# Hybrid attention and mixture-of-experts block on one core: memory attention ordered by head pair, first expert item's transposes moved ahead of the gates' transposes, constant products in routing's waits, overflow rows in two parts, two loads moved to the end

**Profiler page.** How to read it: one execution, slowest core, us unless ns; L and a number is a source line. 1 busy time by engine, 2 the same in 40 slices (tenths; PEclk the granted TensorE clock), 3 DMA queues, 4 the chain that set the end, 5 groups by cost and what they waited for, 6 DMA issues and landing times.

```text
span 1642.7 us, 27022 instructions
## 1 busy us (share of the span) xinstructions
PE 1610.9 (98%) x10105; PEld 1369.7 (83%) x10105; DVE 1080.2 (66%) x1189; ACT 839.6 (51%) x846; POOL 118.3 (7%) x214
## 2 busy tenths in 40 slices
PE   7999999999999999999999999999999999999997
PEld 6878879886888888888888888888888888888885
DVE  4243664434478777677777767777777777777776
ACT  5264675332335455555545555454554545555554
POOL 0011200000000010001000100000010000001000
PEclk9999999999979999999999999999999999999999
DMA  6111162322579999999999999999999999999993
GB/s 214 52 52 52 54 229 103 106 103 103 212 252 308 381 372 374 358 374 373 361 376 373 374 376 361 373 368 367 377 368 368 380 355 375 359 383 382 354 377 120
DMA packets 134662, 476.32 MB, mean 290 GB/s; under 512 B 10305, under 2 KB 10370, under 8 KB 134594
## 3 DMA queue, kind: packets, MB, share of 16 engines
q1 hardware_dynamic: 125906, 449.31, 73.3%
q0 software_dynamic: 7056, 24.78, 6.3%
q10 hardware_dynamic: 1664, 1.74, 0.4%
HBM read 457.31 MB, written 18.48 MB: 290 GB/s over the span
## 4 chain that ended last, share of the span: by engine, by line
PE 97%; ACT 2%; DVE 1%; issue 0%; DMA 0%; POOL 0%; DVEq 0%; ACTq 0%
PE psum L1097 24%; PE psum L1124 22%; PE psum L1156 22%; PE psum L673 16%; PE psum L730 1%; PE psum L889 1%; PE psum L1083 1%; PE psum L1091 1%; PE psum L847 1%; PE psum L975 1%; PE psum L995 1%; PE psum L835 1%; PE psum L860 1%; PE psum L692 0%; PE psum L1014 0%; PE psum L1207 0%
## 5 line engine op out<-in xcount | busy, mean ns | idle before, releaser
L1097 PEld LDWEIGHTS psum<-MIX,ring 128*128 128x128 f32 x4096 | 776.2, 191 | 101.6 <-DVE MIX L2213 2.0
L1097 PE MATMUL psum<-MIX,ring 128*128 128x96 f32 x4096 | 727.0, 260 | 1.7 <-DVE MIX L2213 1.7
L2172 DVE TENSOR_TENSOR ring_split<-ring,w_hi_a 128x2048 fp32r<-128x2048 f32 x64 | 146.4, 2288 | 85.0 <-ACT w_hi_a L1544 84.9
L1124 PE MATMUL psum<-ring_split,xs_hi 128*96 128x512 f32 x512 | 199.4, 435 | 0.0
L2184 DVE TENSOR_TENSOR ring_split<-ring,w_hi_x 128x2048 fp32r<-128x2048 f32 x62 | 141.8, 2288 | 84.8 <-ACT w_hi_x L1555 84.8
L1156 PE MATMUL psum<-ring_split,act_hi 128*96 128x512 f32 x508 | 196.8, 435 | 0.0
L2172 DVE TENSOR_TENSOR ring_split<-ring,w_hi_x 128x2048 fp32r<-128x2048 f32 x64 | 146.4, 2288 | 71.9 <-ACT w_hi_x L1544 71.8
L2184 DVE TENSOR_TENSOR ring_split<-ring,w_hi_a 128x2048 fp32r<-128x2048 f32 x62 | 141.6, 2283 | 0.0
L673 PE MATMUL psum<-ring_split,H_hi 128*128 128x512 f32 (+1 forms) x448 | 132.8, 381 | 0.3 <-DVE VGb L1776 0.3
L1544 ACT ACTIVATE w_hi_a<-ring 128x2048 fp32r<-128x2048 f32 x62 | 117.7, 1898 | 22.3 <-DMA ring<-in_w_gu 22.3
L1572 ACT ACTIVATE xs_hi<-MIX 128x768 fp32r<-128x768 f32 x32 | 27.0, 845 | 190.9 <-DVE MIX L2199 189.3
(11 more groups left out here) (331 smaller groups left out, 2685.2 us busy)
## 6 DMA issues: line engine op xcount, KB each, us to landing
ring<-in_w_gu SPq DMA_DIRECT2D x256, 1024.0 KB, 10.2
ring<-in_w_down SPq DMA_DIRECT2D x128, 1024.0 KB, 12.2
ring<-in_w_in SPq DMA_DIRECT2D x5, 2048.0 KB, 8.9
X<-in_x SPq DMA_DIRECT2D x8, 512.0 KB, 8.4
ring<-in_w_out SPq DMA_DIRECT2D x2, 2048.0 KB, 8.4
ring<-in_w_mk SPq DMA_DIRECT2D x2, 2048.0 KB, 7.7
ring<-in_w_mv SPq DMA_DIRECT2D x2, 2048.0 KB, 7.8
ring<-in_w_mq SPq DMA_DIRECT2D x2, 2048.0 KB, 7.7
```

Source lines behind the costliest of these rows:

```text
L1097: return mm(psum[:, dst, q * C:(q + 1) * C], lhsT=gate_w(k // 2)[:, k % 2, f * P:(f + 1) * P], rhs=xsT[:, k, :], start=k == 0 and q == 0, ...
L1124: x_last = mm(psum[0:C, L0 + half, :], lhsT=rows_, rhs=cols_, start=k == 0 and n == 0, stop=k == KT - 1 and n == 2, skip_group_check=True)
L2172: v.tensor_tensor(lin_lo(c), lin_w(c), chunk_hi(c).bitcast(F32), ALU.subtract)\
```

**Old kernel.**

| | before |
|---|---|
| time, median of 3 (lowest to highest) | 1642.72 us (1641.79 to 1644.39) |
| time of the profiled execution | 1644.48 us |
| its span | 1642.7 us |
| PE busy | 1610.9 us (98%) |
| DVE busy | 1080.2 us (66%) |
| ACT busy | 839.6 us (51%) |
| granted PE clock, mean | 0.989 |
| chain that ended last | PE 97%, ACT 2%, DVE 1% |

**Task.**

```python
# SEQ 512, D_MODEL 1024, MEM_LEN 256, MEM_HEADS 4, MEM_HD 256, 32 experts, top 4, D_EXPERT 1024, float32
def memory_cross_attention(hq, m, w_mq, w_mk, w_mv, w_mo):
    q, k, v = hq @ w_mq, m @ w_mk, m @ w_mv            # split into 4 heads
    s = einsum('bthd,bmhd->bhtm', q, k) * MEM_HD ** -0.5
    p = softmax(s)
    return einsum('bhtm,bmhd->bthd', p, v) @ w_mo

def moe_ffn(h, ...):
    logits = h @ w_router + b_router
    top_vals, top_idx = top_k(logits, 4)
    gates = softmax(top_vals)
    # each chosen (token, expert): gu = x @ w_gu[e] + b_gu[e]; gate, lin = halves of gu
    # act = (clip(lin) + 1) * gate * sigmoid(1.702 * gate);  y = act @ w_down[e] + b_down[e], times its gate
# layer: x += mixer(x);  x += memory_cross_attention(...);  x += moe_ffn(...);  y = RMSNorm(x) * g_final
```

**Change tried.**

- Memory attention: the scores go through all four tiles of head pair 0 and then of pair 1; the softmax is normalized by tile and pair. The transposes of the probabilities and the products with the values are ordered by `ATTEND`.
- Routing: PE computes products of constants (`keep_clock`) that nobody reads: three ahead of the last rank, five ahead of the last part of the table, five ahead of each half of the gates.
- First item: its transposes stand ahead of those of the gates and no longer wait for the table's bank; its first gate blocks read `xs_next`, after the first half of it is written.
- Overflow: `overflow_rows` is split into picks and rows with other DVE work between; the overflow products on PE (16) move from between items 0 and 1 into item 1, and `overflow_out` moves behind `lin_lo_part(1, 3)`.
- The loads of `bias_rows` and `g_fin` move to the end, on SP's queue.

```diff
+ATTEND = [("pT", 0), ("pT", 1), ("oc", 0), ("pT", 2), ("pT", 3), ("oc", 1), ("oc", 2), ("oc", 3)]
...
@@ SP
             for c in range(2, 4):
                 load_down(0, c)
-            sp.dma_start(bias_rows, b_down[0]).then_inc(s_bd, 16)
...
                 sp.dma_start(lin_w(c), down_rows(d, c)).then_inc(s_m[8 + c], 16)
+            sp.dma_start(bias_rows, b_down[0]).then_inc(s_bd, 16)
+            sp.dma_start(g_fin, g_final.rearrange("(a d) -> a d", a=1).broadcast_to([P, D])).then_inc(s_gfin, 16)
...
@@ PE
-            for i in range(TT):
-                for hp in range(2):
+            for hp in range(2):
+                for i in range(TT):
                     b = begin(("sc", i, hp))
...
-            pe.wait_ge(s_prob, TT)
-            for h in range(MEM_HEADS):
-                for mt in range(MT_):
-                    b = begin(("pT", h, mt))
...
+            for stage, h in ATTEND:
+                if stage == "pT":
+                    pe.wait_ge(s_prob, TT * (h // 2 + 1))
                     for mt in range(MT_):
+                        b = begin(("pT", h, mt))
+                        for i in range(TT):
+                            last = nc.tensor.transpose(b[:, i * P:(i + 1) * P],
+                                                       probs[:, i, h, mt * P:(mt + 1) * P], ident[:, :])
+                        done(last)
+                else:
+                    for mt in range(MT_):
+                        wait_emptied(pe, ("pT", h, mt))
+                    for dt in range(2):
+                        b = begin(("oc", h, dt))
...
+            def keep_clock(n):
+                for _ in range(n):
+                    mm(psum[:, 2, 0:P], lhsT=ones[:, :], rhs=ident[:, :], start=True, stop=True)
...
@@ PE, route_ranks
+                if i == TT - 1:
+                    wait_emptied(pe, ("y2", TT - 1, 1))
+                    keep_clock(3)
                 pe.wait_ge(s_picks, i + 1)
...
@@ PE, route_table
+                if i == TT - 1:
+                    keep_clock(5)
                 pe.wait_ge(s_onehot, i + 1)
...
@@ PE, route_gates
                 for i in range(TT):
+                    if i % 2 == 0:
+                        keep_clock(5)
                     pe.wait_ge(s_gatee, i + 1)
...
             def lin_and_gate(t):
                 if first:
-                    pe.wait_ge(s_xs, 1)
+                    pe.wait_ge(s_xhalf, 1)
...
                     for pos in range(8):
-                        gate_block(G0, pos // 4, pos % 4, pos % 4)
-                        g1_last = gate_block(G1, pos // 4, 4 + pos % 4, pos % 4)
+                        gate_block(G0, pos // 4, pos % 4, pos % 4, xs_next)
+                        g1_last = gate_block(G1, pos // 4, 4 + pos % 4, pos % 4, xs_next)
...
+                    if c == 2 and isinstance(t, int) and t == 1:
+                        pe.wait_ge(s_xnext, 2)
+                        pe.wait_ge(s_over, 1)
+                        for n in range(16):
+                            last = mm(psum[0:C, Y0, 0:3 * MORE], lhsT=over_slot[:, n, :], rhs=over_rhs[:, n, :],
+                                      start=n == 0, stop=n == 15)
+                        last.then_inc(s_overt, 1)
...
             pe.sem_inc(s_dused, 4)
-            wait_emptied(pe, ("table",))
             item_transpose(0)
+            route_gates_T()
             lin_and_gate(0)
-            pe.wait_ge(s_xnext, 2)
-            pe.wait_ge(s_over, 1)
-            for n in range(16):
-                last = mm(psum[0:C, Y0, 0:3 * MORE], lhsT=over_slot[:, n, :], rhs=over_rhs[:, n, :],
-                          start=n == 0, stop=n == 15)
-            last.then_inc(s_overt, 1)
             lin_transpose(0)
...
@@ ACT
-            split_chunk_hi("mo1")
-            for h in range(MEM_HEADS):
+            for stage, h in ATTEND:
+                if stage == "pT":
+                    wait_filled(act, ("pT", h, 1))
+                    took(("pT", h, 1), go(probsT[:, h, 1, :], bank(("pT", h, 1)), ACT.Copy))
+                    if h == 3:
+                        split_chunk_hi("mo1")
+                    continue
...
             xT_hi(0)
-            act.dma_start(g_fin, g_final.rearrange("(a d) -> a d", a=1).broadcast_to([P, D]))\
-                .then_inc(s_gfin, 16)
...
@@ DVE
+            def normalize(i, hp):
+                wait_emptied(dve, ("sc", i, hp))
+                c = 4 * i + 2 * hp
+                ch.link(v.reciprocal(row_sum[:, c:c + 2], row_sum[:, c:c + 2]))
+                v.tensor_tensor(probs[:, i, 2 * hp:2 * hp + 2, :], probs[:, i, 2 * hp:2 * hp + 2, :],
+                                row_sum[:, c:c + 2].unsqueeze(2).broadcast_to([P, 2, M]),
                                 ALU.mult).then_inc(s_prob, 1)
...
+            groups = [(i, hp) for hp in range(2) for i in range(TT)]
+            for n in range(2 * TT):
+                score_max(*groups[n])
+                if n > 0:
+                    normalize(*groups[n - 1])
+            normalize(TT - 1, 1)
...
             overflow()
-            overflow_rows()
+            lin_lo_part(1, 0)
+            overflow_picks()
             xT_next(1, 6)
-            lin_lo_part(1, 0)
+            lin_lo_part(1, 1)
             st = Steps(0)
             bias(st, 0)
-            lin_lo_part(1, 1)
             xT_place(1)
+            gate_in(st, 0, 0)
             xT_lo(1)
-            gate_in(st, 0, 0)
-            overflow_out()
+            overflow_rows()
             lin_in(st, 0)
             activate(st, 0, 0)
             a_lo(0, 0)
...
             gate_in(st, 0, 1)
             lin_lo_part(1, 3)
+            overflow_out()
             activate(st, 0, 1)
             down_lo_part(1, 0)
             a_lo(0, 1)
```

More of the change, by code:

```diff
@@ L138, in plan_banks @@
         plan.add(("qm", j), "act" if j % 2 else "dve")
-    for i in range(TT):
-        for hp in range(2):
+    for hp in range(2):
+        for i in range(TT):
             plan.add(("sc", i, hp), "act")
-    for h in range(MEM_HEADS):
-        for mt in range(MT_):
-            plan.add(("pT", h, mt), "act" if mt else "dve")
-    for h in range(MEM_HEADS):
-        for dt in range(2):
-            plan.add(("oc", h, dt), "dve")
+    for step in ATTEND:
+        for part in range(2):
+            plan.add(step + (part,), "act" if step[0] == "pT" and part else "dve")
     most = tuple(range(7))
@@ L434, in build @@
         s_xnext = sem("next_xT_ready")
+        s_xhalf = sem("first_xT_half_ready")
         s_xhi = sem("xT_hi_ready")
@@ L977, in _ @@
                     done(last)
-            pe.wait_ge(s_prob, TT)
-            for h in range(MEM_HEADS):
-                for mt in range(MT_):
-                    b = begin(("pT", h, mt))
[L982 to L985, removed]
             for name in (("vm", 1, 0), ("vm", 1, 1)):
                 wait_emptied(pe, name)
[L988 to L992, removed]
-                    for mt in range(MT_):
[L994 to L997, removed]
+            for stage, h in ATTEND:
+                if stage == "pT":
+                    pe.wait_ge(s_prob, TT * (h // 2 + 1))
+                    for mt in range(MT_):
+                        b = begin(("pT", h, mt))
+                        for i in range(TT):
+                            last = nc.tensor.transpose(b[:, i * P:(i + 1) * P],
[6 more added lines that the diff above has]
+                        b = begin(("oc", h, dt))
+                        for mt in range(MT_):
+                            o = h * 256 + dt * P
+                            last = mm(b, lhsT=vm[:, mt, o:o + P], rhs=probsT[:, h, mt, :],
+                                      start=mt == 0, stop=mt == 1)
+                        done(last)
+            def keep_clock(n):
+                for _ in range(n):
+                    mm(psum[:, 2, 0:P], lhsT=ones[:, :], rhs=ident[:, :], start=True, stop=True)
             def route_transpose(i):
@@ L1070, in _, with route_gates_T @@
             route_gates()
[L1071 to L1074, removed]
+            def route_gates_T():
+                b = begin(("gatesT",))
+                for i in range(TT):
+                    last = mm(b[C:P, i * P:(i + 1) * P], lhsT=gate_e[:, i, :], rhs=ident[:, :],
+                              start=True, stop=True)
+                done(last)
             G0, G1, L0, T0, Y0 = 0, 1, 2, 4, 6
@@ L1093, in lin_transpose, with gate_block @@
                 last.then_inc(s_lt, 1)
-            def gate_block(dst, k, f, q):
+            def gate_block(dst, k, f, q, x=xsT):
                 return mm(psum[:, dst, q * C:(q + 1) * C], lhsT=gate_w(k // 2)[:, k % 2, f * P:(f + 1) * P],
-                          rhs=xsT[:, k, :], start=k == 0 and q == 0, stop=k == KT - 1,
+                          rhs=x[:, k, :], start=k == 0 and q == 0, stop=k == KT - 1,
                           skip_group_check=True)
@@ L1469, in _ @@
                     split_chunk_hi("mo0")
-            for i in range(TT):
```

(38 more changed lines are left out.)

**After the run.** The edit hardly moved the run time (-0.23%).

| | before | after |
|---|---|---|
| time, median of 13 runs each (lowest to highest) | 1642.54 us (1638.30 to 1645.82) | 1638.26 us (1636.89 to 1641.02) |
| ratio to before, 95% interval | | 0.9977 (0.9969 to 0.9984) |
| time of the profiled execution | 1644.48 us | 1637.05 us |
| its span | 1642.7 us | 1635.3 us |
| granted PE clock, mean | 0.989 | 0.997 |

The change made the kernel faster, by 4.3 us between the medians and by 0.23% by the ratio, which is estimated from all runs. The pair of profiled executions differs by 7.4 us, because the one of before was slower than its median and the one of after faster than its own. The profiles show where the time went, and the medians how much it is as a rule.

A forecast was written before the change was run, and what follows sets the result against it. The prediction took PE to bound the kernel, with 97% of the chain of waits. Its terms were 3.5 us (memory attention) + 4.5 (first item) - 3.3 (item 1) = 4.7 us gained, thus 1638.0 us, range 1632.0 to 1642.5.

The forecast's parts named there:

- Memory attention: Where PE idles and transposes probabilities: up to 1.4 us of idle time and 3.3 us of slow clock go; likeliest 3.5 us.
- First item: Routing to first item: gate blocks start about 2.4 us sooner, 3.2 us more if the clock holds; likeliest 4.5 us.
- Item 1: Loss of 3.3 us: PE waits about 1.9 us for ACT's lin rows copy, about 1.4 us more through DVE's order.
- The loads: Loads moved to the end of the kernel: worth nothing measurable.
- the loop: The item loop: unchanged by the change.
- The way to the other side: Clock falls in both places, DVE's order stalls item 1 by 5 us or more: about 1646 us; slower had chance 0.04.

**Why the prediction came out near the result.**

Forecast was 1638.0 us, 4.7 us faster; measured 1638.26 us, 4.3 us faster by the medians, ratio 0.9977 (0.9969 to 0.9984). The main cause is that TensorE no longer runs at half clock in two places, the memory attention (6.8 us of it in the profile of before) and the step from routing to the first item (17.1 us), and that its largest wait in the memory attention is halved. In the profiled pair, one execution of each kernel, about 10 us were gained and 4.4 us given back in item 1. By these profiles each term of the sum was 1.1 or 1.2 us too small, the two gains and the loss alike, so that the errors partly cancelled: 5.9 us against 4.7. That the medians came out at 4.3 us, closer still, is luck, as the clock varies from run to run.

**Memory attention, said to bring 3.5 us (4.7 if the clock held).** In the profiled pair the leg from the scores to the output projection fell from 37.29 to 32.60 us, 4.7 us. The wait fell from 3.47 to 1.62 us (2.1 us had been forecast) and the transposes from 6.59 to 3.8 us at full clock (3.3 us had been forecast). With the attention alone put back into the changed kernel, the wait of 3.48 us returned and the time rose by 0.15%, 2.5 us. The gain depends on how long the clock stays down behind the wait, 3.4 or 6.8 us in two traces with the same wait. The forecast lies between.

**First item, said to bring 4.5 us: the total was too low and its split wrong.** It brought 5.6 us up to item 0's first lin product. The forecast gave 2.4 us to the new order of the transposes and the earlier start on half of the item's rows. With that order put back alone, the gate blocks came only 1.07 us later. The step that failed is taking the gates' transposes as work that PE must finish before the gathered rows can be used: at full clock they fit into the wait for the rows. At half clock the order brought no more. Without the constant products, where the clock was at one half from 451 to 464 us, the gate blocks began only 0.6 us sooner than before the change, as PE waited 0.76 us for the rows. The rest belongs to the clock. In that same kernel item 0's lin products came 3.1 us later than in the changed kernel, and the time was 0.18% (3.0 us) longer. Of the gate blocks alone the forecast took 3.2 us off; they fell from 6.56 to 3.81 us, 2.75 us.

**Item 1, said to give back 3.3 us.** It gave back 4.4 us: from item 0's first lin product to the first down product 46.71 us instead of 42.32 us. The wait for ScalarE's copy of the lin rows came as forecast (1.71 us, forecast 1.9 us). VectorE's waits came to 0.24 and 0.4 us, where 1.4 us was forecast for the late overflow rows. Missed was a half-clock stretch of 3.4 us behind the wait for the copy. It stretched the first products of item 1 from 1.73 us, as they took in a kernel whose clock stayed full there, to 3.15 us, by 1.4 us. These terms make 3.8 of the 4.4 us; the rest is small gaps beside the waits. The overflow products themselves take the same 2.7 us in either place. What moving them cost is the wait that they had filled: from item 0's to item 1's lin products the time fell by only 0.34 us without them. With the overflow part as before in the changed kernel the same leg was 44.37 us, 2.3 us shorter. The times, 1637.47 against 1638.26 us with overlapping intervals, do not settle that gain. The 2.05 us that are then left against before the change come with a 1.85 us wait for VectorE, whose instructions did not become shorter when PE's did (2.29 us for one low part of 128x2048 before and after).

On the clock the Trainium skill, "TensorE: Matmul & The Clock Gate", Terms, says that the penalty of a throttled stretch is its length times the share of the clock withheld, so half of it here. The transposes agree roughly: at full clock they took 3.8 us, with a half-clock stretch of 3.4 us over them 5.35 us, and with one of 6.8 us, some 6 us of it over them, 6.59 us. Behind item 0 it overstates the end effect: where 3.4 us of half clock were absent, the first products were 1.4 us shorter but the leg from item 1's lin to its down products only 0.70 us, because VectorE's low part then became the wait.

**The loads, said to be worth nothing, and the loop, said to be unchanged.** From item 1's first down product to the end it is 1128.8 us in the kernel before, the changed one and all six variants, within 0.1 us, with the loads in either place.

**The way to the other side, the clock falling in both places all the same and item 1 stalled for 5 us or more, to about 1646 us.** It did not come true in the attention or the gates; the clock fell for 3.4 us in item 1, and that place lost 4.4 us.

**What to carry to other kernels.**

Where a tensor-bound kernel has waits of 1 to 3 us between small products, read the granted clock of the stretch behind them. Here 3.5 us of waiting in the memory attention were followed by 2.8 us of slower transposes, and constant products in routing's waits were worth 3 us in the changed kernel. They are no sure remedy: added alone to the kernel before, they raised the mean clock (0.991 to 0.998 in 12 runs, against 0.988 to 0.993), but the gain of 0.11% was not resolved. When work is moved off one place, ask what wait it was filling there and whether its new place has one, and when PE becomes faster in a stretch, look at which engine kept its own pace: here waits for ScalarE (1.7 us) and VectorE (0.6 us) took back 2.3 us in item 1.

**What the runs showed of the hardware that was not expected.**

- The clock fell without any PE wait over 1.4 us near it. In the kernel before, it was at one half for 17.1 us from 454.0 us on; the waits ahead of that were 1.0 and 1.3 us, between products of 32 and 64 columns. PE's timeline there, and the stretch behind it:

```profile
451.83 0.41 PE L1024 MATMUL psum<-QGb,before 128*128 128x32 f32 x2 [0.96 <-DVE QGb L2000]
453.56 1.18 PE L1030 MATMUL psum<-STb,RGb 128*96 128x64 f32 x8 [1.32 <-DVE RGb L2037]
```

```profile
455.00:460.00 5.00, 5.00 (x33) 5.00 (x32) 4.53 (x15) 5.00 (x3) 1.13 (x1) 0.50 0.63 217
```

- The same work met different clocks. A wait of 1.71 us ahead of the gate blocks was followed by half clock with the constant products alone and by full clock with the first item's order as before; one of 1.71 us behind item 0 by half clock in the changed kernel and by full clock in another with the same wait. The memory attention's scores, up to which PE's work is the same in all eight kernels, began between 353.9 us (3.4 us at half clock before them) and 357.9 us (13.7 us). The Trainium skill, "TensorE: Matmul & The Clock Gate", Part 1, calls the number of slow products at a start variable from run to run for the same kernel. The falls seen here stand in the middle of a kernel, and they vary as well.
- In the changed kernel's 13 runs, the four with a mean clock of 0.997 took 1636.9 to 1637.4 us, and the one with 0.993 took 1641.0 us.
